# Three first weight chunks side by side over x, with smaller first pieces and multiplications of zeros ahead

## The diff under test

The rope keys become the third chunk. Three chunks are multiplied together, step by step over x, each into a bank of its own (`acc[0]`, `acc[1]`, `ps_kn`); the first chunk gets split buffers of its own, so that the other two have `hi` and `lo`. The first step has two tiles, and its part of x comes in two loads of one tile. Before them TensorE multiplies a tile of zeros four times. ScalarE reads the rope keys out of their bank in the middle of the `cq` blocks, and the sum of the squared query latents moves into the value projection. The plan's third chunk is shared by all: weights, counters and the order of rounding follow it.

```diff
-PLAN = [("kv", 0), ("kv", 1), *(("cq", k) for k in range(QL // P)), ("kr", 0), ("V", 0)]
+PLAN = [("kv", 0), ("kv", 1), ("kr", 0), *(("cq", k) for k in range(QL // P)), ("V", 0)]
-PIECES = ((0, 0, 2), (0, 2, 4), (1, 0, 4), (0, 4, 8), (1, 4, 8))
-X_PARTS = ((0, 2), (2, 4), (4, 8), (8, 12), (12, 16))
+TRIO = 3
+STEPS = ((0, 2), (2, 4), (4, 8), (8, 12), (12, 16))
+X_PARTS = ((0, 1), (1, 2), (2, 4), (4, 8), (8, 12), (12, 16))
+X_OF = ((0, 1), (2,), (3,), (4,), (5,))
+USED = {(1, 1): 4, (2, 0): 2, (2, 1): 6, (1, 0): 1}
...
+        first_banks = (acc[0], acc[1], ps_kn)
...
-            for c in range(2, 6):
+            for s, (a, b) in enumerate(STEPS):
+                for c in range(TRIO):
+                    if s == 0 and c == 1:
+                        for n in X_OF[s]:
+                            x_load(n)
+                    if s and c == 0:
+                        x_load(X_OF[s][0])
+                    if (s, c) == (0, 1):
+                        continue
+                    landed = w_part[TRIO * s + c] if s < len(STEPS) - 1 else raw_landed[c]
+                    sp.dma_start(raw[c][:, a * P:b * P], w_in[c, :, a * P:b * P]).then_inc(landed, 16)
+            for c in range(TRIO, 6):
                 load(w_in[c], c)
...
-            def first_pair():
+            def first_three():
+                pe.wait_ge(sem["meta_pad"], 1)
+                for n in range(4):
+                    mm(ps_x[:, 0:FRAMES], sum_sq[:, 0:P], sum_sq[:])
+                for s, (k0, k1) in enumerate(STEPS):
+                    for c in range(TRIO):
+                        if s < len(STEPS) - 1:
+                            pe.wait_ge(sem["part_lo"], TRIO * s + c + 1)
+                        else:
+                            pe.wait_ge(sem["lo_ready"], 2 * c + 2)
+                        for k in range(k0, k1):
+                            if c == 0:
+                                pe.wait_ge(sem["x_lo"], k + 1)
+                            m = narrow_step(c, k, first_banks[c])
+                        if k1 == KT // 2 and c:
                             m.then_inc(sem["chunk_used"], 1)
+                        if k1 == KT:
+                            m.then_inc(sem["chunk_used"], 2 if c == 2 else 1)
...
                     for t0, tn in TOKEN_TILES:
+                        if n == 2:
+                            pe.wait_ge(sem["kr_in"], 1)
                         if n == 3:
                             pe.wait_ge(sem["kv_var"], 1)
+                            pe.wait_ge(sem["cq_sum"], QL // P)
+                            for t in range(TILES):
+                                m = mm(acc[0][:, t:t + 1], cq_ss[:, t * P:t * P + P], ones[:, 0:1])
+                            m.then_inc(sem["col_ps"], 1)
                         if n == 5:
-                            pe.wait_ge(sem["fq_v"], 1)
+                            pe.wait_ge(sem["fq_x"], 1)
...
-            first_pair()
+            first_three()
...
             frames(("cq", 3))
-            narrow(("kr", 0))
-            pe.wait_ge(sem["cq_sum"], QL // P)
-            for n in range(TILES):
-                m = mm(ps_y[:, TILES + n:TILES + n + 1], cq_ss[:, n * P:n * P + P], ones[:, 0:1])
-            m.then_inc(sem["col_ps"], 1)
-
             mla_all_values()
+            pe.wait_ge(sem["fq_v"], 1)
...
-                act.wait_ge(sem["chunk_used"], 2 * (c - 2) + part + 1 + 2 * more)
+                act.wait_ge(sem["chunk_used"], USED.get((c - 2, part), 2 * (c - 2) + part + 1) + 2 * more)
...
+            for s in range(len(STEPS)):
+                if s == 0:
+                    piece_hi(s, 0)
+                    act.wait_ge(sem["gains_landed"], 16)
+                for n in X_OF[s]:
+                    x_round(n)
+                for c in range(1 if s == 0 else 0, TRIO):
+                    piece_hi(s, c)
+
+            split_hi(3, 0)
+            split_hi(3, 1)
             x_square(0)
             x_square(1)
-            split_hi(3, 0)
-            split_hi(3, 1)
+            split_hi(4, 0)
+            split_hi(4, 1)
             x_square(2)
             x_square(3)
...
             act.activation(kv_f[:], kv_var[:], ACT.Sqrt, bias=eps, scale=1.0 / KVL).then_inc(sem["kv_sd"], 1)
+            copy(zk[:], ps_kn[:, 0:TOK])
+            copy(swk[0:64, :], ps_kn[64:128, 0:TOK])
+            copy(swk[64:128, :], ps_kn[0:64, 0:TOK]).then_inc(sem["kr_in"], 1)
             cq_block(2)
...
-            crossed(("kr", 0), zk, swk)
...
-            split_lo(2, 0)
-            split_lo(2, 1)
-            kv_read(0)
...
             split_lo(3, 0)
             split_lo(3, 1)
+            kv_read(0)
             kv_read(1)
+            split_lo(4, 0)
+            split_lo(4, 1)
             x_sum(8, 4)
```

More of the change, by code:

```diff
@@ L36 @@
 CHUNK_OF = {name: c for c, name in enumerate(PLAN)}
-BLOCK_OF = {name: b for b, name in enumerate(n for n in PLAN if n[0] not in "VM")}
+BLOCK_OF = {name: b for b, name in enumerate(n for n in PLAN if n[0] not in ("V", "M", "kr"))}
 HALF_OF = {name: w for w, name in enumerate(n for n in PLAN if n[0] in ("cq", "q", "gate"))}
@@ L91 @@
 gains_landed consts_landed table_in
-w_0a w_0b w_0c w_1a w_1c part_hi part_lo""".split()
+kr_in part_hi part_lo""".split()
 def hymba_block(nc, w_in, w_o, w_up, w_down, x_all, x_frames, gains_in, consts_in, gfin_in, out):
@@ L99, in hymba_block @@
         raw_landed = [ctx.enter_context(nc.semaphore(f"raw_landed{i}")) for i in range(RAWS)]
+        w_part = [ctx.enter_context(nc.semaphore(f"w_part{i}")) for i in range(TRIO * (len(STEPS) - 1))]
         x_part = [ctx.enter_context(nc.semaphore(f"x_part{i}")) for i in range(len(X_PARTS))]
@@ L207, in hymba_block @@
         fin_rstd = place("fin_rstd", [TILES])
+        here[0] = hid_at + 2 * KT * TOK * 4
+        first_hi = place("first_hi", [W], F32R)
+        assert here[0] <= hid_at + (2 * KT * TOK + HEADS * FRAMES) * 4
+        here[0] += QL // P * FRAMES * 4
+        first_lo = place("first_lo", [W], F32R)
         def bank(name):
@@ L250, in load @@
                 sp.dma_start(raw[c % RAWS][:], src).then_inc(raw_landed[c % RAWS], 16)
-            def piece(c, a, b, landed):
-                sp.dma_start(raw[c][:, a * P:b * P], w_in[c, :, a * P:b * P]).then_inc(landed, 16)
             def x_load(n):
@@ L345, in narrow_step @@
             def narrow_step(c, k, b):
-                a = acc[b % 2][:, 0:TOK]
-                wh = hi[c % 2][:, k * P:k * P + P]
-                wl = lo[c % 2][:, k * P:k * P + P]
+                a = b[:, 0:TOK]
+                wh = (first_hi if c == 0 else hi[c % 2])[:, k * P:k * P + P]
+                wl = (first_lo if c == 0 else lo[c % 2])[:, k * P:k * P + P]
                 mm(a, wl, xs[:, k, 0:TOK], k == 0, False)
@@ L361, in narrow @@
                         ready(k)
-                    m = narrow_step(c, k, b)
+                    m = narrow_step(c, k, acc[b % 2])
                     if k % 8 == 7:
                         m.then_inc(sem["chunk_used"], 1)
-            def first_pair():
[L368 to L382, removed]
+            def first_three():
[13 more added lines that the diff above has]
+                        if k1 == KT // 2 and c:
                             m.then_inc(sem["chunk_used"], 1)
-                    m.then_inc(sem["chunk_used"], 1)
+                        if k1 == KT:
+                            m.then_inc(sem["chunk_used"], 2 if c == 2 else 1)
             def frames(name, ready=None):
@@ L691, in _, with piece_hi @@
             act.dma_start(gains[:], gains_in).then_inc(sem["gains_landed"], 16)
-            act.dma_start(x_in[:, 0:2, :], x_all[:, 0:2, :]).then_inc(x_part[0], 16)
+            a, b = STEPS[0]
+            act.dma_start(raw[1][:, a * P:b * P], w_in[1, :, a * P:b * P]).then_inc(w_part[1], 16)
             act.wait_ge(sem["meta_pad"], 1)
             copy(cen[:], sum_sq[:]).then_inc(sem["table_in"], 1)
-            def piece_hi(c, a, b, landed):
-                act.wait_ge(landed, 16)
-                return copy(hi[c][:, a * P:b * P], raw[c][:, a * P:b * P])
+            def piece_hi(s, c):
+                a, b = STEPS[s]
+                last = s == len(STEPS) - 1
+                act.wait_ge(raw_landed[c] if last else w_part[TRIO * s + c], 16)
+                o = (first_hi if c == 0 else hi[c % 2])[:, a * P:b * P]
+                copy(o, raw[c][:, a * P:b * P]).then_inc(*((sem["hi_ready"], 2) if last else (sem["part_hi"], 1)))
             def x_round(n):
@@ L987, in x_rest, with piece_lo @@
                                          op1=ALU.subtract).then_inc(sem["x_lo"], 1)
-            def piece_lo(c, a, b, done, count):
-                dve.wait_ge(sem[done], count)
+            def piece_lo(s, c):
+                a, b = STEPS[s]
+                last = s == len(STEPS) - 1
+                dve.wait_ge(*((sem["hi_ready"], 2 * c + 2) if last else (sem["part_hi"], TRIO * s + c + 1)))
                 q = slice(a * P, b * P)
```

(31 more changed lines are left out.)

## The program it belongs to

```python
u = rmsnorm(h, norm_mix_g)
rq, rk, rv, rg, cq, ckv, kr = split(u @ w_in, ...)   # 2048 -> 4 x 1024, 512, 256, 64
ret_out = silu(rg) * head_groupnorm(retention(rope(rq), rope(rk), rv))
c_q, c_kv = rmsnorm(cq, q_norm_g), rmsnorm(ckv, kv_norm_g)
q = c_q @ w_uq                                      # 8 heads of 128 + 64
mla_out = rmsnorm(attention(q, c_kv, rope(kr)) @ w_uv, mla_out_g)
h = h + concat(ret_out, mla_out) @ w_o
h = h + square(relu(rmsnorm(h, norm_mlp_g) @ w_up)) @ w_down
out = rmsnorm(h[frames], final_norm_g)
```

## Baseline

| | |
|---|---|
| median of 3 runs | 1150.55 us (1150.55 to 1150.57) |
| profiled execution | 1150.26 us, span 1148.5 us |
| PE busy in the span | 1130.3 us (98%) |
| DVE busy, ACT busy | 713.4 us (62%), 599.8 us (52%) |
| PE busy, 0 to 40 us | 32.92 us |
| PE busy, 40 to 50, 50 to 60, 60 to 70 us | 8.67, 10.00, 9.14 us |
| DVE busy, 40 to 50, 50 to 60, 60 to 70 us | 9.27, 9.52, 6.39 us |
| PE waits in the first 110 us | 6.9 us (first x tile), 1.3 us (DVE `cq`), 0.9 us (DVE `v_all`) |
| DMA, 10 to 30 us | 418 to 429 GB/s |

### Its profile

One profiled execution on the slowest core, in us unless ns is written; L12 is line 12 of the kernel. 1 busy time (PEld: TensorE's weight loads), 2 busy tenths in 40 slices (PEclk: granted clock), 3 DMA queues, 4 the chain that ended last, 5 costly groups with the idle time before them and its releaser, 6 DMA issues.

```text
span 1148.5 us, 16769 instructions
## 1 busy us (share of the span) xinstructions
PE 1130.3 (98%) x6284; PEld 977.7 (85%) x6284; DVE 713.4 (62%) x940; ACT 599.8 (52%) x896; POOL 74.1 (6%) x82
## 2 busy tenths in 40 slices
PE   7999999999999999999999999999999999999997
PEld 7889999999978888888888888888888888888885
DVE  6976767777687666666664444445666665454453
ACT  8564656566556556555554433334555555344342
POOL 0001110111124330000000000000000000000000
PEclk9999999999999999999999999999999999999999
DMA  9544444433346545555555555555555555555541
GB/s 367 195 147 147 147 147 147 147 124 137 144 164 211 217 180 186 187 192 193 190 183 184 187 193 197 192 183 183 186 186 189 193 194 186 183 187 189 197 160 74
DMA packets 29573, 206.64 MB, mean 180 GB/s; under 512 B 3408, under 2 KB 3664, under 8 KB 5200
## 3 DMA queue, kind: packets, MB, share of 16 engines
q1 hardware_dynamic: 29232, 205.58, 50.1%
q10 hardware_dynamic: 288, 0.31, 0.1%
HBM read 203.79 MB, written 2.10 MB: 179 GB/s over the span
## 4 chain that ended last, share of the span: by engine, by line
PE 94%; DVE 3%; ACT 2%; DMA 1%; issue 0%; SPq 0%; DVEq 0%
PE acc L311 55%; PE ps_qn L311 10%; PE ps_qr L311 9%; PE ps_v L311 8%; PE ps_kn L311 8%; PE ps_x L311 2%; PE ps_y L311 1%; DVE lo L968 1%; DMA x_in<-x_all 1%; DVE x_sq L968 0%; ACT hi L665 0%; ACT x_sq L707 0%; DVE hid L1266 0%; ACT xs L703 0%; DVE mla_o L968 0%
## 5 line engine op out<-in xcount | busy, mean ns | idle before, releaser
L968 DVE TENSOR_TENSOR lo<-raw,hi 128x1024 fp32r<-128x1024 f32 (+1 forms) x379 | 463.2, 1223 | 300.3 <-ACT hi L665 296.4
L311 PE MATMUL acc<-xs,hi 128*128 128x512 f32 (+1 forms) x1952 | 586.9, 363 | 0.0
L665 ACT ACTIVATE hi<-raw 128x1024 fp32r<-128x1024 f32 (+1 forms) x379 | 397.7, 1050 | 306.9 <-PE ps_v L311 106.2
L311 PE MATMUL acc<-xs,lo 128*128 128x256 f32 (+1 forms) x1648 | 456.0, 285 | 8.4 <-DVE xs L985 6.9
L311 PEld LDWEIGHTS acc<-xs,hi 128*128 128x128 f32 x1952 | 345.5, 189 | 53.3 <-issue 1.7
L311 PEld LDWEIGHTS acc<-xs,lo 128*128 128x128 f32 x1648 | 311.7, 189 | 16.0 <-issue 6.9
L665 ACT ACTIVATE half_b<-acc 128x256 f32<-128x256 f32 x100 | 38.2, 382 | 154.4 <-PE acc L311 154.3
L311 PE MATMUL ps_v<-hi,hid 128*128 128x512 f32 x256 | 101.4, 396 | 0.0
L311 PE MATMUL ps_kn<-hi,hid 128*128 128x512 f32 x256 | 100.7, 393 | 0.0
L311 PE MATMUL ps_qr<-hi,hid 128*128 128x512 f32 x256 | 100.3, 396 | 0.0
L311 PE MATMUL ps_qn<-hi,hid 128*128 128x512 f32 x256 | 99.6, 393 | 0.0
(11 more groups left out here) (231 smaller groups left out, 950.9 us busy)
## 6 DMA issues: line engine op xcount, KB each, us to landing
raw<-w_up SPq DMA_DIRECT2D x64, 1024.0 KB, 4.7
raw<-w_down SPq DMA_DIRECT2D x64, 1024.0 KB, 4.7
raw<-w_in SPq DMA_DIRECT2D x42, 1024.0 KB, 4.8
raw<-w_o SPq DMA_DIRECT2D x16, 1024.0 KB, 4.8
h_res<-x_frames SPq DMA_DIRECT2D x1, 2048.0 KB, 7.5
x_in<-x_all SPq DMA_DIRECT2D x3, 544.0 KB, 7.2
consts<-consts_in SPq DMA_DIRECT2D x1, 1217.5 KB, 10.0
raw<-w_in SPq DMA_DIRECT2D x2, 512.0 KB, 8.7
```

The source lines that it names most:

```text
L311: return pe.matmul(o, l, m, start=start, stop=stop)
L665: return act.activation(o, i, ACT.Copy)
L968: return dve.tensor_tensor(o, a, b, op)
```

## Measured

Change in run time: +0.41%.

The kernel takes 1155.19 us (median of 6 runs, 1155.04 to 1155.81) against 1150.49 us of the kernel before, measured beside it: a ratio of 1.0041, interval 1.003 to 1.0053. It is slower by 4.7 us. The span of the profiled execution grew from 1148.5 to 1153.3 us.

A forecast was written before the change was run, and what follows sets the result against it. TensorE was taken to bound the kernel; some 3 us of its own gain would be outweighed by late squares, moving the first queries from 63.09 to near 65 us, a shift all later work inherits: 1152.3 us, range 1148.2 to 1155.0.

The forecast's parts named there:

- the first latent queries start near 65 us: After the value projection: rope rotation and value copies run late, so the queries start near 65 us, against 63.09 before.
- The squares end 4 to 5 us later: ScalarE, early: a further chunk's rounding (about 2 us) and a 2 to 3 us wait delay the squares' end from 25.91.
- ScalarE's wait: Before the next chunk's rounding: ScalarE stands 2 to 3 us until TensorE leaves the second chunk, near 23 us.
- TensorE starts 1 us earlier: At the kernel's start: smaller first pieces let TensorE begin 1 us earlier.
- The projection waits till about 55 us: Value projection: without the rope block's cover it waits for the scaled key-value latents till about 55 us.
- The projection takes 8.5 us: Value projection: once started near 55 us, it takes 8.5 us.
- The zeros at the start save up to 2 us of slow multiplications, of which 1 us counts: First seven tiles: warming zeros avoid 0.68 us tiles, 2 us at most; counted as 1 us because TensorE starves again.
- the smaller pieces starve TensorE again: Kernel's start: at full rate the smaller pieces starve TensorE, so 1 us is counted of at most 2 us.
- TensorE alone would gain some 3 us: Front and rope chunk: warm start, earlier start and the vanished 1.3 us wait would gain TensorE alone some 3 us.
- Everything after the queries inherits the shift: From the first latent queries on: everything is gapless and inherits their shift, from 63.09 to near 65 us.

## Looking back

### Why the prediction was right about the mechanism and wrong in two sizes

Forecast were 1152.3 us and a range up to 1155.0; it took 1155.19. The forecast had the first latent queries start near 65 us, and they start at 67.88: the miss of 2.9 us lies there. The value projection begins at 56.37 instead of 55 (1.4 us) and takes 10.66 us instead of 8.5 (2.2 us), and the queries follow 0.85 us behind it instead of 1.5.

The main cause of the loss is the late squares of x. ScalarE finished them 6.84 us later than in the kernel before, because the change puts the rounding of a further chunk and a wait for TensorE ahead of them; a serial chain of sums, roots and scaled latents hangs on them, and the rope block that used to keep TensorE busy during it had been moved to the front. Two runs show it for the squares. Delaying only them in the kernel before, by 7.0 us, raised its time from 1150.4 to 1157.5 us. Moving the squares, their first sums and the reading of the key-value blocks forward in the changed kernel lowered its time from 1155.2 to 1152.0 us. The other 1.5 us stayed: with the squares early the key-value latents still come at 54.59 us (49.45 in the kernel before), because TensorE, with the rope block ahead, ends the second `cq` block, on which the chain also hangs, only at 40.05 us. That is read from one trace, of an execution 1.3 us longer than the median; no run moved the rope block back, so its share is not shown by itself.

Point by point:

- *The squares end 4 to 5 us later.* Right in kind, too small. The forecast had the fifth chunk's rounding (1.90 us measured) and ScalarE's wait (2 to 3 us forecast, 2.27 measured behind TensorE). That the wait fits is luck, for both its ends came later: TensorE left the second chunk at 25.75 us and not near 23. The forecast's own sum, 48 tiles of 0.38 us from 6 us on, gives 24.2, and slow first tiles and a wait of 1.40 us for pieces come on top. It left out that the front itself ends later: the three chunks are rounded 1.43 us after the same work was done before, and the fourth chunk's weights come 1.10 us late. Of the smaller pieces the forecast counted only that TensorE starts 1 us earlier (it did, at 5.48 instead of 6.93 us). DMA moved 279 GB/s from 5 to 10 us and 358 from 10 to 15, against 364 and 420 before; that this is why the front ends later was not tried.
- *The projection waits till about 55 us.* It waited till 56.37, for 3.75 us, on the key-value latents; the step is right in kind, and 1.4 us short because the squares are. (45.49 us and 4 to 5 us of delay and the 3.96 us that `ckvs` came behind it before make 53.5 to 54.5; with the measured 6.84 us they make 56.3.)
- *The projection takes 8.5 us.* This step failed: it took 10.66 us, of which 0.34 us are the sums of squared latents that now stand inside it. The forecast priced the wait, but put at nothing what the wait does to the engine behind it: the granted clock fell to 0.50, the lower of TensorE's two levels, from 58 to 60 us, and by the traces that cost 1.84 us. With multiplications of zeros in the wait the clock stayed at 1.00, the projection took 9.1 us, and the kernel 1153.58 us. The Trainium skill (TensorE: Matmul & The Clock Gate, section "HAM oscillation — how this bites in real kernels") says that a wait for data can put the engine back to half rate, so that the next stretch starts slowly; the trace agrees, with 0.43 us from one 512-column multiplication to the next in that stretch and 0.23 us in the kernel before, except that the slow stretch does not begin at once: the first of them behind the wait still took 0.23 us.
- *The zeros at the start save up to 2 us of slow multiplications, of which 1 us counts.* Wrong for the time: without them the kernel took 1155.09 us. In the execution profiled a tile's step fell from 0.68 to 0.38 us near 9.5 us with them and near 9.1 us without. In two other profiled executions with the same zeros, of kernels changed only further on, the step was 0.38 us from the second tile on, so they can save the slow tiles; but TensorE then waited for the third step over x all the same, till 13.48 and 12.85 us. That the smaller pieces starve TensorE again was right: it stood 1.40 us for the third step, till 13.42.
- *TensorE alone would gain some 3 us.* It was 0.73 us ahead at the end of the last `cq` block (52.62, against 53.35 for `cq` and rope block before). The 1.3 us wait ahead of the rope block went, but 1.40 us at the third step and 1.35 us for the key-value blocks to be read out of their banks came instead. With the squares equally late the changed kernel took 1155.2 us and the kernel before 1157.5 us; the new order may be worth that much, but the two differ in more than the order.
- *Everything after the queries inherits the shift.* Right: the queries start 4.79 us later, and the span is 4.8 us longer.

### What to carry to other kernels

Moving a block of matrix work forward can lose more than it gains if a serial chain of other engines ran under its cover, or if a link of that chain waits for a block that now comes behind it (here the second `cq` block, whose end moved to 40.05 us); ask first when that chain ends, and which in-order engine now does more before its first link. Put the first link of such a chain (here the squares) ahead of any work that waits for the engine that is to be kept busy. The Trainium skill (Perfetto Trace Analysis, section "Optimization Strategies") has it as "When the matmul engine is idle waiting for other engines to finish their work, optimize those engines that are blocking the critical path to keep the matmul engine going." Here the queue order alone was worth 3.2 us (1155.2 to 1152.0 us).

A wait of TensorE must be priced with what comes behind it: here the 3.75 us ahead of the value projection drew 1.6 to 1.8 us of slow clock after them.

### What the runs showed of the hardware

- With four multiplications of zeros at the start, busy from 1.11 to 4.89 us, the high rate came sooner in some executions only. Of four profiled executions with them, two show a step of 0.38 us per tile from the second real tile on (from 5.99 and 6.12 us), and in two it falls from 0.68 us near 9.5 us. In three executions without them (the kernel before, the same with late squares, and the changed kernel without the zeros) it falls near 11.9, 10.1 and 9.1 us. What decides it was not tried. The row of granted clocks reads 1.00 all along there, so at the start only the spacing of the multiplications shows the low rate.
- The low clock came behind a wait of 2.03 us as well as behind one of 3.75 us (granted clock 0.50 from 57 to 59 us in the kernel with early squares), and not at once: the first multiplications behind the wait still took 0.23 us. In the same execution it came behind a wait of 2.42 us as well (0.50 from 15 to 18 us).
- With early squares the time spread over 3.4 us from run to run (1150.51 to 1153.93), with zeros in the wait as well over 1.2 us, and in the change as it was made over 0.8 us. With early squares the spread goes with the mean granted clock: it was 0.997 or 0.998 in the seven executions up to 1152.4 us, and 0.995 or 0.996 in the three above 1153 us. Why the clock falls in some executions and not in others was not tried.
